# Constant products in TensorE's waits for a norm's token tiles, and the second embedding product moved between the tiles' transposes

## The edit

`keep_busy` multiplies a tile of ones by itself into a PSUM bank that nothing reads then; it gets the bank as an argument. `turn_x` calls it: 6 products ahead of tile 0 in the calls 1, 2, 5 and 6, and 14 products between the tiles in the calls 1, 2, 4, 5 and 6. In the calls 3 and 7 `embedding(1)` runs between the tiles in place of constant products; it waits for the statistics of the second tile, which VectorE takes once it has read the banks that the product writes.

```diff
-            def turn_x(n, src):
-
+            def turn_x(n, src, between=None):
+
+                if n > 0 and n % 4 in (1, 2):
+                    keep_busy(6, 0)
                 for t in range(TT):
                     if n == 0:
                         pe.wait_ge(x_in[t], 16)
+                    if t == 1 and between is not None:
+                        between()
+                    elif t == 1 and n > 0:
+                        keep_busy(14, 0)
                     for k in range(KD):
...
-            def keep_busy(count):
+            def keep_busy(count, bank):
 
                 for _ in range(count):
-                    nc.tensor.matmul(ps[:, 7, 0:P], ones_d[:, :], ones_d[:, :], start=True, stop=True, skip_group_check=True)
+                    nc.tensor.matmul(ps[:, bank, 0:P], ones_d[:, :], ones_d[:, :], start=True, stop=True, skip_group_check=True)
 
             pe.wait_ge(ones_made, 1)
-            keep_busy(8)
+            keep_busy(8, 7)
             pe.wait_ge(ident_in, 16)
             turn_x(0, xtok)
-            keep_busy(8)
+            keep_busy(8, 7)
...
                 embedding(0)
-                turn_x(nn + 3, xtok)
-                embedding(1).then_inc(chunk_used, 1)
+
+                def embedding_rest():
+
+                    pe.wait_ge(var_made, 2 * (nn + 3))
+                    embedding(1).then_inc(chunk_used, 1)
+
+                turn_x(nn + 3, xtok, embedding_rest)
```

## The program it belongs to

```python
for i in range(DEPTH):   # DEPTH = 2
    x = _layernorm(DEEPNORM_ALPHA * x + FFN_RESIDUAL * _swiglu(x, ffn_w_in[i, 0], ffn_w_out[i, 0]), ln_g[i, 0], ln_b[i, 0])
    mix = _token_mix(x, w_in[i], ...)          # one input projection, four gated branches, output product
    x = _layernorm(DEEPNORM_ALPHA * x + mix, ln_g[i, 1], ln_b[i, 1])
    x = _layernorm(DEEPNORM_ALPHA * x + FFN_RESIDUAL * _swiglu(x, ffn_w_in[i, 1], ffn_w_out[i, 1]), ln_g[i, 2], ln_b[i, 2])
    e = jax.nn.sigmoid(x @ ple_gate_w[i] + ple_gate_b[i]) * (p[i] @ ple_w[i])
    x = _layernorm(DEEPNORM_ALPHA * x + e, ln_g[i, 3], ln_b[i, 3])
return x
```

## Baseline

| | |
|---|---|
| time, median of 3 runs | 1507.65 us (1506.26 to 1509.09) |
| profiled execution, its time and its span | 1508.07 us, 1506.3 us |
| PE (TensorE matmul) busy | 1445.1 us, 96% |
| DVE (VectorE) busy | 980.7 us, 65% |
| ACT (ScalarE) busy | 665.0 us, 44% |
| mean granted TensorE clock | 0.975 |
| PE, line 1398 (transposes), waiting for DVE's xtok | 35.1 us in 12 waits, the longest 4.3 us |

### Profiler output for the unedited kernel

How to read it: one execution, slowest core, us unless ns; L and a number is a source line. 1 busy time by engine, 2 the same in 40 slices (tenths; PEclk the granted TensorE clock), 3 DMA queues, 4 the chain that set the end, 5 groups by cost and what they waited for, 6 DMA issues and landing times.

```text
span 1506.3 us, 24801 instructions
## 1 busy us (share of the span) xinstructions
PE 1445.1 (96%) x10362; PEld 1360.7 (90%) x10362; DVE 980.7 (65%) x1091; ACT 665.0 (44%) x649; POOL 53.2 (4%) x102
## 2 busy tenths in 40 slices
PE   8999989999999899999789999899999998999996
PEld 8999979999999799998689999799999997999974
DVE  4544477889786854445764445678897867545466
ACT  4443434844545444434343444357435454444432
POOL 5000000000000200000000000000000001000000
PEclk9999989999999999999989999899999999999998
DMA  9655535455535576564556555345455546555541
GB/s 322 199 176 192 190 112 169 139 196 170 176 109 191 181 219 194 171 193 166 167 173 194 193 182 181 112 168 168 168 168 168 166 154 207 181 190 186 190 134 66
DMA packets 168028, 262.96 MB, mean 175 GB/s; under 512 B 8958, under 2 KB 101456, under 8 KB 167952
## 3 DMA queue, kind: packets, MB, share of 16 engines
q1 hardware_dynamic: 163616, 249.66, 51.0%
q0 software_dynamic: 4336, 12.20, 2.7%
HBM read 260.77 MB, written 1.05 MB: 174 GB/s over the span
## 4 chain that ended last, share of the span: by engine, by line
PE 89%; DVE 8%; DMA 1%; ACT 1%; issue 1%; SPq 0%; DVEq 0%; ACTq 0%
PE ps L1240 27%; PE ps L1242 27%; PE ps L1241 27%; PE ps L1469 3%; DVE big L886 2%; DVE big L822 2%; PE ps L1273 1%; PE ps L1275 1%; PE ps L1280 1%; DVE xtok L827 1%; DVE big L846 1%; DVE stats L833 1%; DMA raw<-in_ffn_w_in 1%; PE ps L1398 1%; DVE wlo L758 1%
## 5 line engine op out<-in xcount | busy, mean ns | idle before, releaser
L758 DVE TENSOR_TENSOR wlo<-raw,whi 128x2048 fp32r<-128x2048 f32 x230 | 524.9, 2289 | 344.9 <-ACT whi L532 344.7
L532 ACT CAST whi<-raw 128x2048 fp32r<-128x2048 f32 x230 | 438.3, 1908 | 525.6 <-PE ps L1242 482.1
L1240 PE MATMUL ps<-xhi,whi 128*128 128x256 f32 x2272 | 643.9, 283 | 3.4 <-DVE S L773 3.2
L1242 PE MATMUL ps<-xhi,wlo 128*128 128x256 f32 x2272 | 641.3, 282 | 0.0
L1241 PE MATMUL ps<-xlo,whi 128*128 128x256 f32 x2272 | 640.8, 282 | 0.0
L1240 PEld LDWEIGHTS ps<-xhi,whi 128*128 128x128 f32 x2272 | 429.3, 189 | 5.8 <-DVE wlo L758 3.4
L1241 PEld LDWEIGHTS ps<-xlo,whi 128*128 128x128 f32 x2272 | 429.6, 189 | 1.7
L1242 PEld LDWEIGHTS ps<-xhi,wlo 128*128 128x128 f32 x2272 | 429.2, 189 | 0.0
L1242 PE MATMUL ps<-whi,hid 128*128 128x512 f32 x352 | 138.9, 395 | 0.0
L1240 PE MATMUL ps<-whi,hid 128*128 128x512 f32 x352 | 138.8, 394 | 0.0
L1241 PE MATMUL ps<-wlo,hid 128*128 128x512 f32 x352 | 138.8, 394 | 0.0
(11 more groups left out here) (238 smaller groups left out, 1311.4 us busy)
## 6 DMA issues: line engine op xcount, KB each, us to landing
raw<-in_ffn_w_in SPq DMA_DIRECT2D x172, 512.0 KB, 4.7
raw<-in_w_in SPq DMA_DIRECT2D x140, 512.0 KB, 4.6
raw<-in_ffn_w_out SPq DMA_DIRECT2D x88, 512.0 KB, 4.2
raw<-in_w_br SPq DMA_DIRECT2D x32, 512.0 KB, 4.8
raw<-in_w_out SPq DMA_DIRECT2D x16, 512.0 KB, 4.8
raw<-in_ple_gate_w SPq DMA_DIRECT2D x16, 512.0 KB, 4.8
g_bc<-in_ln_g POOLq DMA_DIRECT2D x8, 512.0 KB, 4.5
b_bc<-in_ln_b POOLq DMA_DIRECT2D x8, 512.0 KB, 5.8
```

Source lines behind the costliest of these rows:

```text
L532: nc.scalar.copy(whi[:, slot, :], raw[:, slot, :]).then_inc(whi_made, 1)
L758: nc.vector.tensor_tensor(wlo[:, slot, :], raw[:, slot, :], whi[:, slot, :].bitcast(F32), ALU.subtract).then_inc(wlo_made, 1)
L1240: nc.tensor.matmul(dst, a_hi, b_hi, start=start, stop=False, skip_group_check=True)
L1242: return nc.tensor.matmul(dst, a_lo, b_hi, start=False, stop=stop, skip_group_check=True)
```

## Timing with the edit

New time over old: 0.9968, so close to no change.

The kernel with the change took 1503.6 us, the median of 20 runs (1499.59 to 1508.72), against 1507.57 us for the kernel before (20 runs, 1505.45 to 1512.6). The two medians are 4.0 us apart. The ratio estimated from all these runs is 0.9968, with a 95% interval of 0.9958 to 0.9977: 4.8 us less (3.5 to 6.3). The profiled execution took 1501.46 us, with a span of 1499.7 us.

A forecast was written before the change was run, and what follows sets the result against it. TensorE, busy for 96% of the span, was taken to set the time. Savings of 9.2 + 0.5 + 1.0 = 10.7 us, less about 1 us of overrun, gave 9.7 us: 1498 us, range 1493.5 to 1503.5.

The forecast's parts named there:

- The clock holds, and the products fit into the waits: At the norms' waits for token tiles: fillers lie in the waits and should hold the clock; the waits themselves stay.
- The 1 us set aside for an overrun: Deduction from the 10.7 us sum: about 1 us for fillers that run past the tile.
- The forecast's rival: Clock falls despite fillers; 28 passes take 5.9 us where 2.65 are free; five turns lose 3 us each: 1522 us; slower 0.05.
- 2.3 us saved in each of four turns: Behind the second tile: 0.7 us of its transposes and 1.6 us of first products saved per turn, 9.2 us in four.
- What is won stays won: Taken for granted in the 9.2 us: the 2.3 us saved per turn counts in full toward the kernel's time.
- 0.5 us in the turn into layer two: Nothing runs ahead of the first tile there, so fillers begin at half clock and overrun; 0.5 us saved.
- The second embedding product's move into the third turn's wait: Third norm of each layer: product leaves the path, gate product waits for x's low halves; 0.5 us saved, twice.
- the new idle time could cost the clock: Third norm: over 2 us idle may bring half clock into the gate product, so 1.5 us saved is counted as 0.5.

## Afterwards

### Why the prediction had the direction and was twice too large

The forecast was 1498 us, 9.7 us less; measured were 1503.6 us, about 4.8 us less by the ratio, and so at the upper edge of the forecast's range (1493.5 to 1503.5 us). The main cause of the measured gain is the granted clock: with constant products in the waits TensorE's clock stands at 1.00 behind the second token tile in all five turns (calls of `turn_x`) that have them, where it was 0.50 to 0.58; below, half clock is a granted clock of 0.50. With the constant products alone the kernel took 1502.69 us (ratio 0.9957), with the embedding product's move alone 1508.37 us, against 1508.39 us of the kernel before (ratio 1.0).

- **The clock holds, and the products fit into the waits: right.** The 14 constant products between the tiles took 3.29 us after the first norm and ended 0.2 us ahead of the second tile. The 1 us set aside for an overrun was not needed. The forecast's rival, constant products at half clock that hold up five turns and end at 1522 us, did not come.
- **2.3 us saved in each of four turns, those after the first and second norms of the two layers, 9.2 us: too large.** The first turn gave 2.17 us (second tile to the second half of the first products: 208.99 to 218.18 us before, 208.59 to 215.61 us with the change). But all four were priced by it. After the second norm half clock ended sooner even before the change: about 3.8 us behind the start of the second tile's transposes, not 5.6 us. The second turn gave 1.38 us.
- **What is won stays won (taken for granted in that sum): wrong in the second feed-forward stages, which follow the second turn of each layer.** Behind the second turn of layer one the same products ran slower, 178.71 us instead of 177.51 us to the next norm, so 1.20 of 1.38 us went back; from norm to norm, and as a mean of the traces, each of these two turns gave 0.33 us where 2.3 us were counted. That is the largest part of the shortfall, about 4 us. The pace is taken anew at the entry of the stage's loop; what sets it is open.
- **0.5 us in the turn into layer two: too small.** The forecast let the constant products run past the tile there. They took 4.03 us, partly at half clock, but the wait is 4.34 us in the kernel before, not the 2.65 us of the first norm, and they ended 0.51 us ahead of the tile; the turn gave 1.32 us.
- **The second embedding product's move into the third turn's wait, 0.5 us saved per layer: wrong in sign.** The gate product behind it did start 1.43 us earlier, close to the 1.5 us counted. The forecast saw that the new idle time could cost the clock, and counted that at less than it was: 2.57 us idle were followed by half clock into the gate product, which took 0.26 us more than was won, as a mean per layer. With the embedding product computed a second time in that wait the clock stayed at 1.00, the stage fell from 36.4 to 34.8 us, and the kernel took 1500.07 us (ratio 0.9945).

The stages add up to 5.6 us: 4.1 us in the two mixer stages behind the first turns, 0.7 us in the two second feed-forward stages, 1.3 us in the turn into layer two, less 0.5 us in the two gate stages. Two errors pointed the other way, the 1 us of overrun that did not come and 0.8 us too little for the turn into layer two. That they made up for part of the others, and the total still met the range's edge, is luck.

The Trainium skill, page "TensorE: Matmul & The Clock Gate", section "What's actually happening", says that half clock is TensorE's default and that activity lifts it. By that rule useless products are worth their place and idle time costs twice. The traces agree: 0.50 to 0.58 behind the waits without the constant products, 1.00 with them.

### What to carry to other kernels

Where TensorE waits a few microseconds and its work is then on the path, look at the granted clock behind the wait, and price each place by its own window, not by the first. Products of constants that ended just before the wait did cost nothing here and held the clock. When work is moved into a wait, look at the place that it leaves: if a wait opens there, half clock behind it can take back what was saved.

### What the runs showed of the hardware

- The same loop of products has two paces at a granted clock of 1.00. In the second feed-forward stage three products of 256 columns, one after another, take 356 or 360 ns (from their starts, as means: 118.7 and 120.0 ns each), and from the loop's entry to its end it keeps one of them. All eight such stages behind constant products had 178.70 to 178.72 us from the embedding input's transposes to the next norm; of the four without, three had 177.50, 177.51 and 177.64 us and one 178.71 us. What sets the pace is open. The Trainium skill, page "TensorE: Matmul & The Clock Gate", section "Back-to-back issue gap", has N / 2.4 + 2.5 ns at full clock as the gap of an isolated product of N columns, so an estimate of 109 ns for 256. The products here come with a weight load each, and neither pace reaches that.
- A wait of 2.57 us was enough for half clock (0.50, 1.2 GHz of 2.4) in the products behind it, and in layer one of the change's first trace the clock fell only after work had begun again: the products behind the wait start at 719.88, 720.22, 720.45 and 720.74 us, and from there 0.43 us apart. In layer two of the same trace they are slow from the first on: 1461.15, 1461.65 and 1462.07 us. So the price of a wait is read behind it, not in it.
